# Halo keys and values in one PSUM bank, the norm's summing and turning later in the matmul stream, distance bias masked once on GpSimd and scaled by ScalarE

## The chip, the cores and the metric

One Trainium2 chip, 8 cores, one launch. Each core computes 512 of the 4096 tokens and works without the others. The time is the device time of the slowest core, in microseconds (us). TensorE is called PE, VectorE DVE, ScalarE ACT, GpSimd POOL and SyncE SP, as in the profile.

## The reference, cut to what matters

```python
h = rms_norm(x, norm_g)                       # x (4096, 1024), float32
q, k, v, z_a, u_b, z_b, g_a, g_b = split(h @ w_in)
r, j = arange(128), arange(384)
dist = abs(r[:, None] - (j[None, :] - 128))
mask = (dist <= 128) & valid                  # valid: key inside the sequence
scores = q @ k_window.T * 64 ** -0.5 - 2.0 ** -(head + 1) * dist      # 8 heads
p = softmax(where(mask, scores, -1e30) with a sink logit)
attn = (p @ v_window) * silu(z_a)
pool = per-group linear map of (centred window means of u_b - u_b) * silu(z_b)
merged = sigmoid(g_a) * (attn @ w_branch_a) + sigmoid(g_b) * (pool @ w_branch_b)
out = rms_norm(x + merged @ w_out, final_norm_g)
```

## The kernel before

Every core takes its 512 tokens and a halo of 128 on each side (768 columns, features on the partitions). Products are made in three passes of split float32 (high times high, high times low, low times high), so each weight tile is split into `w_hi` (by ACT, L491) and `w_lo` (by DVE, L717). The input projection is a stream of weight tiles of 128 outputs on PE: first `keys_and_values` for the own tokens and the halo, then `dense` for q0 to q3, za0 to za3, and then the attention steps, gates and output. A `dense` tile is 8 k-steps of three matmuls with 512 columns (L1044 to L1046). The products are made of x times the gain; the norm's factor `rstd` is multiplied in when DVE reads a bank (`read_dense`), so `rstd` has to be known only then.

The order on each engine is the order in the program, and engines wait for each other by semaphores. The factor `rstd` comes by this path: ACT squares the 8 input slices, POOL and DVE add them (L369, L752, L755), ACT and DVE split the sum (L533, L759), PE sums over partitions with 12 small matmuls (`reduce_squares`, L1107 and L1108), DVE makes mean squares (`x_ms`, L773), POOL takes the power -0.5 (`x_rstd`, L374), DVE widens it to 6 x 128 columns (L779), PE transposes that with 6 transposes (`turn_rstd`, L1114), and ACT copies it into `rstd_row` (`keep_rstd`, L537 and L538). Both PE steps stand between k-steps of q0 and q1:

```python
keys_and_values()
dense(("q", 0), range(0, 7))
reduce_squares()
dense(("q", 0), range(7, KD))
dense(("q", 1), range(0, 3))
turn_rstd()
dense(("q", 1), range(3, KD))
```

After `rstd` DVE reads k, v and q0, and then for each q tile: `read_dense`, the split of the weight tile that is three tiles ahead, and `query_lo` (L829), which waits for ACT's `query_hi` (L569). After q0 it also makes `k_lo` (L821), of which ACT copies the two halves (`key_lo_both`, L554). The split on DVE at q1 is that of za0's weights, the one at q2 that of za1's. `turn_v` (L1120) transposes v on PE between q3 and za0.

The distance bias of the 8 heads (`bias`, bf16, 8 x 384 columns) is made by POOL after `x_rstd`: eight scalings of `dist` (L379), two masks of all 3072 columns (L382, L386), a copy of its first block (L392) and the edge mask (L395). DVE reads it first in the attention (`maxima`, L865). `dist` lies in the tile `prod`; ACT takes its absolute value (L529).

Of the kernel before, what the change touches and what calls it, by code (L numbers as in the profile page):

```python
# [20 lines left out]
ALU = mybir.AluOpType  # L21
ACT = mybir.ActivationFunctionType

CORES = 8
P = 128
# [3 lines left out]
NH = 8  # L29
# [2 lines left out]
NG = len(WINDOWS)  # L32
EPS = 1e-6
MASKED = -1e30
T = S // CORES
NB = T // P
KD = D // P
# [29 lines left out]
    if t[0] not in ("mix", "ab", "out"):  # L67
        DENSE += [t, ("u_end", t[1])] if t[0] == "u" else [t]

DENSE_BANK = {t: (6, 7, 4, 5)[i % 4] if t in HEAD_TILES else 6 + i % 2 for i, t in enumerate(DENSE)}  # L70
BEFORE = {t: max((i for i, o in enumerate(DENSE[:n]) if DENSE_BANK[o] == DENSE_BANK[t]), default=None)
          for n, t in enumerate(DENSE)}

# [10 lines left out]
def build(nc, x, x_t, w_in_t, w_ab_t, w_out_t, pool_w, attn_sink, pool_scale, norm_g_t, final_g,  # L84
          edge_mask, edge_counts, out):
    with ExitStack() as ctx:
# [3 lines left out]
        def sem(name):  # L90
            return ctx.enter_context(nc.semaphore(name))
# [73 lines left out]

        bank = [ctx.enter_context(nc.psum_tensor(f"bank{i}", [P, T], F32)) for i in range(8)]
        mix_bank, pv_bank, t_bank = bank[1], bank[2], bank[3:6]
        halo_bank = {"k": bank[0], "v": bank[1]}
        ssq_bank = bank[2][:, 0:8 * NT]

        turned_halo = bank[2][:, HALO:2 * HALO].rearrange("p (b t) -> p b t", b=2)
# [2 lines left out]
        def halo(a):  # L174
            return a.rearrange("p (b t) -> p b t", t=P)[:, 0:NT:NT - 1, :]
# [6 lines left out]
        made = sem("made")  # L182
        const_done = sem("const_done")
        dist_abs = sem("dist_abs")
        ones_done = sem("ones_done")
        xt_in = [sem(f"xt_in{k}") for k in range(KD)]
        early_in = [[sem(f"early_in{w}{half}") for half in range(2)] for w in range(EARLY)]
# [71 lines left out]
        stored = sem("stored")  # L259

        N_CONST = 5
        N_MADE = 17

        def dense_index(t):
            return DENSE.index(t) + 1
# [83 lines left out]
        def _(pool):  # L349
# [20 lines left out]
                                        ALU.add).then_inc(summed_first, 1)  # L370


            pool.wait_ge(x_ms_done, 1)
            nc.gpsimd.tensor_tensor(x_rstd[:, :], x_ms[:, :], minus_half[:, :],  # L374
                                    ALU.pow).then_inc(x_rstd_done, 1)

            pool.wait_ge(dist_abs, 1)
            for hd in range(NH):
                nc.gpsimd.tensor_scalar(bias[:, hd, :], dist, -(2.0 ** -(hd + 1)), 1.0,  # L379
                                        ALU.mult, ALU.mult).then_inc(made, 1)  # L380
            pool.wait_ge(made, 13)
            nc.gpsimd.affine_select(out=bias[:, :, :], in_=bias[:, :, :], compare_op=ALU.is_ge, fill=MASKED,  # L382
                                    base=0, pattern=[[0, NH], [1, 3 * P]], channel_multiplier=-1)\
                     .then_inc(made, 1)
            pool.wait_ge(made, 14)
            nc.gpsimd.affine_select(out=bias[:, :, :], in_=bias[:, :, :], compare_op=ALU.is_ge, fill=MASKED,  # L386
                                    base=2 * P, pattern=[[0, NH], [-1, 3 * P]], channel_multiplier=1)\
                     .then_inc(made, 1)

            pool.wait_ge(made, 15)  # L390
            pool.wait_ge(const_in, 16 * N_CONST)
            nc.gpsimd.tensor_scalar(bias_before[:, :, :], bias[:, :, 0:P], 1.0, 0.0, ALU.mult,  # L392
                                    ALU.add).then_inc(made, 1)
            pool.wait_ge(made, 16)
            nc.gpsimd.tensor_scalar(bias[:, :, 0:P], bias[:, :, 0:P], 1.0, edges[:, 0:1], ALU.mult,  # L395
                                    ALU.add).then_inc(made, 1)

# [84 lines left out]
        def _(act):  # L482
# [57 lines left out]
            def key_hi():  # L540
# [5 lines left out]
                        ins = nc.scalar.activation(k_hi[kv][to, :], k_t[rows, :], ACT.Copy)  # L546
                ins.then_inc(k_hi_done, 1)

            def key_lo_both():

                act.wait_ge(k_lo_done, 1)
                for kv in range(2):
                    rows, to = slice(kv * HD, (kv + 1) * HD), slice((1 - kv) * HD, (2 - kv) * HD)
                    ins = nc.scalar.activation(k_lo[kv][to, :], k_lo[kv][rows, :].bitcast(F32), ACT.Copy)  # L554
                ins.then_inc(k_lo_both, 1)
# [107 lines left out]
            for j in range(4):  # L663
                split(INDEX[("q", j)] + SPLITS)
                if j == 0:
                    key_hi()
                if j == 1:
                    key_lo_both()
                query_hi(j)
            value_hi()  # L670
# [39 lines left out]
        def _(dve):  # L710
            def split(w):

                if w >= NW:
                    return
                n = cols_of(TILES[w][0])
                dve.wait_ge(split_hi, split_count(w))
                nc.vector.tensor_tensor(w_lo[:, w % SPLITS, 0:n], raw[:, w % RAWS, 0:n],  # L717
                                        w_hi[:, w % SPLITS, 0:n].bitcast(F32),
                                        ALU.subtract).then_inc(split_lo, 1)
# [51 lines left out]
            def mean_squares():  # L771
                dve.wait_ge(ss_reduced, 1)
                nc.vector.tensor_scalar(x_ms[:, :], ssq_bank[:, 0:8 * NT:8], 1.0 / D, EPS, ALU.mult,  # L773
                                        ALU.add).then_inc(x_ms_done, 1)
# [7 lines left out]
            def read_dense(t):  # L782

                kind, j = t
                src, rstd = bank[DENSE_BANK[t]][:, :], rstd_row[:, OWN]
                if kind == "u":
                    dve.wait_ge(u_first, j + 1)
                else:
                    dve.wait_ge(tile_done, INDEX[("u", j) if kind == "u_end" else t] + 1)
                if kind in ("k", "v"):  # L790
                    dve.wait_ge(rstd_done, 1)
                    to = k_t if kind == "k" else v_t
                    nc.vector.tensor_tensor(halo(to),
                                            halo_bank[kind][:, 0:HALO].rearrange("p (b t) -> p b t", b=2),
                                            halo(rstd_row[:, :]), ALU.mult)
                    dst = to[:, OWN]
                elif kind == "q":
                    nc.vector.scalar_tensor_tensor(scratch[:, j % 2, :], src, HD ** -0.5, rstd, ALU.mult,
                                                   ALU.mult).then_inc(dense_read, 1)
                    return  # L800
                elif kind == "za":
                    dst = za[:, j, :]
                elif kind == "zb":
                    if j >= 2:
                        dve.wait_ge(po_lo_done, j - 1)
                    dst = zb[:, j % 2, :]
                elif kind in ("u", "u_end"):
                    at = UH if kind == "u_end" else 0
                    dst, src = u[:, j, at:at + UH], src[:, 0:UH]
                    rstd = rstd_row[:, P - EDGE + at:P - EDGE + at + UH]  # L810
                else:
                    if j < 2:
                        dve.wait_ge(pt_done, 3 * UNITS)
                    dst = gate[:, j % 2, "ab".index(kind[1]), :]
                nc.vector.tensor_tensor(dst, src, rstd, ALU.mult).then_inc(dense_read, 1)  # L815
# [156 lines left out]

            split(INDEX[("k", 0)] + SPLITS)
            mean_squares()
            split(INDEX[("v", 0)] + SPLITS)
            widen_rstd()
            read_dense(("k", 0))
            read_dense(("v", 0))
            for j in range(4):
# [61 lines left out]
        def _(pe):  # L1041
# [30 lines left out]
            def keys_and_values():  # L1072


                def own_and_halo(t, k, w_part, h_part, start, stop):
                    stationary = w_part[:, INDEX[t], k * P:(k + 1) * P]
                    nc.tensor.matmul(bank[DENSE_BANK[t]][:, :], stationary, h_part[:, k, OWN], start=start,
                                     stop=stop)
                    return nc.tensor.matmul(halo_bank[t[0]][:, 0:HALO].rearrange("p (b t) -> p b t", b=2),
                                            stationary, halo(h_part[:, k, :]), start=start, stop=stop)  # L1080

                tiles = (("k", 0), ("v", 0))
                for k in range(KD):
                    half, first = k * P // HALF, k * P % HALF == 0
                    pe.wait_ge(h_hi_done, k + 1)
                    for t in tiles:
                        if first:
                            pe.wait_ge(split_hi, EARLY * half + INDEX[t] + 1)
                        own_and_halo(t, k, w_hi, h_hi, k == 0, False)
                    pe.wait_ge(h_lo_done, k + 1)  # L1090
                    for t in tiles:
                        own_and_halo(t, k, w_hi, h_lo, False, False)
                    for t in tiles:
                        if first:
                            pe.wait_ge(split_lo, EARLY * half + INDEX[t] + 1)
                        ins = own_and_halo(t, k, w_lo, h_hi, False, k == KD - 1)
                        if k == KD - 1:
                            ins.then_inc(tile_done, 1)
# [108 lines left out]
                ins = nc.tensor.matmul(bank[4][:, 0:n], ident[:, :], scratch[:, 0, 0:n], start=True, stop=True)  # L1207
            ins.then_inc(warmed, 1)
            keys_and_values()
            dense(("q", 0), range(0, 7))  # L1210
            reduce_squares()
            dense(("q", 0), range(7, KD))
            dense(("q", 1), range(0, 3))
            turn_rstd()
            dense(("q", 1), range(3, KD))
            dense(("q", 2))
            dense(("q", 3))
            turn_v()
# [105 lines left out]
```

## Time and profile before

| what | us |
|---|---|
| median of 3 runs (lowest, highest) | 349.99 (349.90, 350.64) |
| the profiled execution's own time | 349.74 |
| its span, slowest core (core 1) | 348.0 |
| spans of the other cores | 346.5 to 347.9 |
| PE busy in the span of core 1 | 333.6 (96%) |
| DVE, ACT, POOL busy | 217.3, 155.4, 65.2 |

The span runs from the first to the last instruction of a core; the time holds what lies around it too. Busy times are shares of one span and say nothing of which engine the others wait for at a given place.

### The profile page before, as it was taken

The numbers are of one execution on the slowest core, as the hardware profiler recorded it, in microseconds if no ns is written. First come the engines' busy times: TensorE is split into PE (matmuls) and PEld (weight loads), VectorE is DVE, ScalarE is ACT, GpSimd is POOL, SyncE is SP. The second block draws the span as 40 slices with busy tenths as digits, with TensorE's granted clock in tenths as the row PEclk, the third lists the DMA queues.
The fourth block names the chain that finished last, engine by engine and source line by source line (L and its number), as shares of the span: only waits on it lengthen the run. The fifth ranks groups of instructions, "written<-read, shape, count | busy, mean of one in ns | idle before, by whom it ended". The sixth has DMA issues, their size and how long they took to land.

```text
span 348.0 us, 4197 instructions; the slowest of 8 cores (346.5 to 348.0 us)
## 1 busy us (share of the span) xinstructions
PE 333.6 (96%) x1596; PEld 275.6 (79%) x1596; DVE 217.3 (62%) x347; ACT 155.4 (45%) x274; POOL 65.2 (19%) x58
## 2 busy tenths in 40 slices
PE   6999999999999999999999999999999999999991
PEld 3787787889898897988688888888888888888881
DVE  2698699758798989989655435353535353512166
ACT  3593456436668767776352322313132332312142
POOL 1070890000205438066420000000000000000031
PEclk9999999999999999999999999999999999999998
DMA  7971313222001121102374551313232332230015
GB/s 192 273 264 62 121 63 95 93 85 99 8 8 54 62 69 61 66 5 70 113 205 164 175 181 60 122 61 121 69 115 81 101 114 77 110 123 0 0 51 192
DMA packets 12213, 34.67 MB, mean 100 GB/s; under 512 B 2336, under 2 KB 2848, under 8 KB 12192
## 3 DMA queue, kind: packets, MB, share of 16 engines
q1 hardware_dynamic: 12048, 34.39, 30.7%
q8 instruction: 13, 0.21, 0.2%
q14 instruction: 8, 0.07, 0.1%
q10 hardware_dynamic: 144, 0.00, 0.0%
HBM read 32.29 MB, written 2.10 MB: 99 GB/s over the span
## 4 chain that ended last, share of the span: by engine, by line
PE 74%; DVE 14%; DMA 3%; ACT 3%; issue 3%; SPq 1%; POOL 1%; POOLq 0%; DVEq 0%
PE bank L1044 22%; PE bank L1046 22%; PE bank L1045 22%; DMA arena_f<-in_x_t 3%; DVE w_lo L717 3%; PE bank L1152 3%; DVE h_lo L723 2%; PE bank L1137 2%; DVE k_lo L821 1%; PE bank L1139 1%; PE bank L1164 1%; PE bank L1165 1%; DVE u L752 1%; ACT h_hi L496 1%; DVE arena_f L815 1%
## 5 line engine op out<-in xcount | busy, mean ns | idle before, releaser
L1044 PE MATMUL bank<-h_hi,w_hi 128*128 128x512 f32 (+1 forms) x288 | 107.8, 374 | 1.2 <-DVE w_lo L717 1.2
L1046 PE MATMUL bank<-h_hi,w_lo 128*128 128x512 f32 (+1 forms) x288 | 106.7, 370 | 0.0
L1045 PE MATMUL bank<-h_lo,w_hi 128*128 128x512 f32 (+1 forms) x288 | 106.7, 370 | 0.0
L717 DVE TENSOR_TENSOR w_lo<-raw,w_hi 128x1024 fp32r<-128x1024 f32 (+1 forms) x52 | 63.0, 1218 | 52.6 <-ACT w_hi L491 52.6
L1044 PEld LDWEIGHTS bank<-h_hi,w_hi 128*128 128x128 f32 x288 | 54.3, 188 | 11.1 <-DVE w_lo L717 1.9
L1046 PEld LDWEIGHTS bank<-h_hi,w_lo 128*128 128x128 f32 x288 | 54.3, 189 | 9.9
L1045 PEld LDWEIGHTS bank<-h_lo,w_hi 128*128 128x128 f32 x288 | 54.3, 189 | 9.3
L491 ACT ACTIVATE w_hi<-raw 128x1024 fp32r<-128x1024 f32 (+1 forms) x52 | 51.0, 989 | 20.1 <-PE bank L1046 20.1
L473 POOL TENSOR_TENSOR y_rstd<-y_ms,minus_half 128x1 f32<-128x1 f32 x4 | 2.6, 661 | 162.3 <-DVE y_ms L953 162.2
L587 ACT ACTIVATE arena_f<-arena_f 128x512 f32<-128x512 f32 x16 | 10.1, 632 | 45.5 <-DVE arena_f L815 45.5
L815 DVE TENSOR_TENSOR arena_f<-bank,rstd_row 128x512 f32<-128x512 f32 x26 | 17.8, 685 | 18.6 <-PE bank L1046 18.6
L1046 PE MATMUL bank<-w_hi,arena_r 128*128 128x512 f32 x64 | 25.3, 395 | 0.0
L1045 PE MATMUL bank<-w_lo,arena_r 128*128 128x512 f32 x64 | 25.2, 394 | 0.0
L1044 PE MATMUL bank<-w_hi,arena_r 128*128 128x512 f32 x64 | 25.2, 394 | 0.0
L629 ACT ACTIVATE arena_r<-arena_f 128x512 fp32r<-128x512 f32 x8 | 5.1, 632 | 42.5 <-DVE arena_f L937 42.5
L865 DVE CUSTOM_DVE_ANT_0 arena_f<-bank,bias 128x384 f32<-128x384 f32 x32 | 17.1, 553 | 6.6 <-PE bank L1139 6.2
L934 DVE SCALAR_TENSOR_TENSOR arena_f<-arena_f,bank 128x512 f32<-128x512 f32 x16 | 10.3, 683 | 16.1 <-PE bank L1046 16.1
L593 ACT ACTIVATE arena_f<-arena_f,minus_max 128x384 f32<-128x384 f32 x32 | 19.3, 618 | 1.7 <-DVE minus_max L870 1.7
L605 ACT ACTIVATE arena_r<-bank 128x512 fp32r<-128x512 f32 x24 | 12.6, 599 | 9.1 <-PE bank L1152 9.1
L723 DVE SCALAR_TENSOR_TENSOR h_lo<-arena_f,g_col,h_hi 128x768 fp32r<-128x768 f32 x8 | 12.1, 1535 | 6.3 <-ACT h_hi L496 6.3
L892 DVE TENSOR_TENSOR arena_r<-bank,arena_r 128x512 fp32r<-128x512 f32 x24 | 15.0, 679 | 0.3
L1046 PEld LDWEIGHTS bank<-w_hi,arena_r 128*128 128x128 f32 x64 | 12.1, 188 | 2.8
(143 smaller groups left out, 523.7 us busy)
## 6 DMA issues: line engine op xcount, KB each, us to landing
raw<-in_w_in SPq DMA_DIRECT2D x32, 512.0 KB, 3.3
raw<-in_w_ab SPq DMA_DIRECT2D x8, 512.0 KB, 3.6
raw<-in_w_out SPq DMA_DIRECT2D x8, 512.0 KB, 3.3
arena_f<-in_x_t SPq DMA_DIRECT2D x8, 384.0 KB, 11.0
arena_f<-in_x SPq DMA_DIRECT2D x4, 512.0 KB, 5.2
out<-arena_f SPq DMA_DIRECT2D x8, 256.0 KB, 2.1
raw<-in_w_in SPq DMA_DIRECT2D x4, 256.0 KB, 7.0
g_final<-in_final_g SPq DMA_DIRECT2D x1, 512.0 KB, 12.6
```

The costliest lines, as they stand in the source:

```text
L491: nc.scalar.activation(w_hi[:, w % SPLITS, 0:n], raw[:, w % RAWS, 0:n], ACT.Copy).then_inc(split_hi, 1)
L593: nc.scalar.activation(pj, pj, ACT.Exp, bias=minus_max[:, n % 2, j:j + 1], accum_out=row_sum[:, n % 2, j:j + 1])
L605: nc.scalar.activation(pt_hi[kt], t_bank[kt][:, :], ACT.Copy).then_inc(pt_hi_done, 1)
L717: nc.vector.tensor_tensor(w_lo[:, w % SPLITS, 0:n], raw[:, w % RAWS, 0:n], w_hi[:, w % SPLITS, 0:n].bitcast(F32), ALU.subtract).then_inc(s ...
L723: nc.vector.scalar_tensor_tensor(h_lo[:, k, :], xt[:, k, :], g_col[:, k:k + 1], h_hi[:, k, :].bitcast(F32), ALU.mult, ALU.subtract).then_i ...
L815: nc.vector.tensor_tensor(dst, src, rstd, ALU.mult).then_inc(dense_read, 1)
L865: nc.vector.tensor_tensor_reduce(p[:, n % 2, j, :], bank[j % 2][:, 0:3 * P], bias[:, kv * G + j, :], 1.0, -3.0e38, ALU.add, ALU.max, row_m ...
L892: nc.vector.tensor_tensor(pt_lo[kt], t_bank[kt][:, :], pt_hi[kt].bitcast(F32), ALU.subtract).then_inc(pt_lo_done, 1)
L1044: nc.tensor.matmul(dst, a[0], b[0], start=start, stop=False)
L1045: nc.tensor.matmul(dst, a[0], b[1], start=False, stop=False)
L1046: return nc.tensor.matmul(dst, a[1], b[0], start=False, stop=stop)
L1152: ins = nc.tensor.transpose(t_bank[kt][:, j * P:(j + 1) * P], p[:, n % 2, j, kt * P:(kt + 1) * P], ident[:, :])
```

## The change

Four edits, all in the first 55 us of the program:

- The halo products of v go to the second half of the bank that holds those of k (`bank[0]`), and only the first matmul of k starts the accumulation there. `bank[1]` is then free, and the banks of q2 to za3 are given anew (`HEAD_BANKS`).
- `reduce_squares` stands two k-steps later on PE (after the first k-step of q1), `turn_rstd` also two (before the sixth). Four k-steps lie between them, as before.
- On DVE `widen_rstd` stands ahead of the split of weight tile 4 and no longer behind it.
- POOL masks `dist` itself, twice 384 columns of float32, ahead of the power for `x_rstd`. The eight scalings are done by ACT (`scale_distances`, after its split of tile 6, ahead of `key_lo_both`). POOL's copy and edge mask wait for these.

```diff
+FAR = -MASKED * 2.0 ** 8
-DENSE_BANK = {t: (6, 7, 4, 5)[i % 4] if t in HEAD_TILES else 6 + i % 2 for i, t in enumerate(DENSE)}
+HEAD_BANKS = (6, 7, 4, 5, 1, 6, 7, 4, 5, 7)
+DENSE_BANK = {t: HEAD_BANKS[i] if t in HEAD_TILES else 6 + i % 2 for i, t in enumerate(DENSE)}
-        halo_bank = {"k": bank[0], "v": bank[1]}
+        halo_bank = {"k": bank[0][:, 0:HALO], "v": bank[0][:, HALO:2 * HALO]}
...
+            pool.wait_ge(dist_abs, 1)
+            nc.gpsimd.affine_select(out=dist, in_=dist, compare_op=ALU.is_ge, fill=FAR,
+                                    base=0, pattern=[[1, 3 * P]], channel_multiplier=-1)\
+                     .then_inc(made, 1)
+            pool.wait_ge(made, 6)
+            nc.gpsimd.affine_select(out=dist, in_=dist, compare_op=ALU.is_ge, fill=FAR,
+                                    base=2 * P, pattern=[[-1, 3 * P]], channel_multiplier=1)\
+                     .then_inc(made, 1)
+
             pool.wait_ge(x_ms_done, 1)
             nc.gpsimd.tensor_tensor(x_rstd[:, :], x_ms[:, :], minus_half[:, :],
                                     ALU.pow).then_inc(x_rstd_done, 1)
-            pool.wait_ge(dist_abs, 1)
-            for hd in range(NH):
-                nc.gpsimd.tensor_scalar(bias[:, hd, :], dist, -(2.0 ** -(hd + 1)), 1.0,
-                                        ALU.mult, ALU.mult).then_inc(made, 1)
...
-            pool.wait_ge(made, 15)
+            pool.wait_ge(bias_scaled, 1)
             pool.wait_ge(const_in, 16 * N_CONST)
...
+            def scale_distances():
+                act.wait_ge(made, 7)
+                for hd in range(NH):
+                    ins = nc.scalar.activation(bias[:, hd, :], dist, ACT.Copy, scale=-(2.0 ** -(hd + 1)))
+                ins.then_inc(bias_scaled, 1)
...
                 if j == 1:
+                    scale_distances()
                     key_lo_both()
...
             mean_squares()
+            widen_rstd()
             split(INDEX[("v", 0)] + SPLITS)
-            widen_rstd()
...
-                    return nc.tensor.matmul(halo_bank[t[0]][:, 0:HALO].rearrange("p (b t) -> p b t", b=2),
-                                            stationary, halo(h_part[:, k, :]), start=start, stop=stop)
+                    return nc.tensor.matmul(halo_bank[t[0]].rearrange("p (b t) -> p b t", b=2),
+                                            stationary, halo(h_part[:, k, :]), start=start and t[0] == "k",
+                                            stop=stop, skip_group_check=True)
...
-            dense(("q", 0), range(0, 7))
+            dense(("q", 0))
+            dense(("q", 1), range(0, 1))
             reduce_squares()
-            dense(("q", 0), range(7, KD))
-            dense(("q", 1), range(0, 3))
+            dense(("q", 1), range(1, 5))
             turn_rstd()
-            dense(("q", 1), range(3, KD))
+            dense(("q", 1), range(5, KD))
```

POOL's queue before, from the third addition of squares on (`scratch`) to the edge mask:

```order
L369 TENSOR_TENSOR scratch<-scratch,rstd_row 128x768
L374 TENSOR_TENSOR x_rstd<-x_ms,minus_half 128x6
L379 TENSOR_SCALAR bias<-prod 128x384 x8
L382 AFFINE_SELECT bias<-bias 128x3072
L386 AFFINE_SELECT bias<-bias 128x3072
L392 TENSOR_SCALAR bias_before<-bias 128x1024
L395 TENSOR_SCALAR bias<-bias,edges 128x8x128
```

The same stretch of the changed kernel, whose lines are numbered by its own file:

```order
L372 TENSOR_TENSOR scratch<-scratch,rstd_row 128x768
L377 AFFINE_SELECT prod<-prod 128x384
L381 AFFINE_SELECT prod<-prod 128x384
L386 TENSOR_TENSOR x_rstd<-x_ms,minus_half 128x6
L391 TENSOR_SCALAR bias_before<-bias 128x1024
L394 TENSOR_SCALAR bias<-bias,edges 128x8x128
```

The two masks are an eighth as wide and stand ahead of the power; the scalings are gone from this queue. ACT has them now, between its split of tile 6 and the copies of `k_lo`:

```order
L545 ACTIVATE arena_r<-arena_f 64x768 x4
L575 ACTIVATE qa<-scratch 64x512 x2
L490 ACTIVATE w_hi<-raw 128x1024
L552 ACTIVATE bias<-prod 128x384 x8
L560 ACTIVATE k_lo<-k_lo 64x768 x2
L575 ACTIVATE qa<-scratch 64x512 x2
L490 ACTIVATE w_hi<-raw 128x1024
```

The rows around L552 stood in this order before, without it. On DVE the copy that widens `x_rstd` has changed places with a weight split; this is the queue of the changed kernel from the mean squares on (before, L717 stood between `x_ms` and the copy):

```order
L724 TENSOR_TENSOR w_lo<-raw,w_hi 128x1024
L780 TENSOR_SCALAR x_ms<-bank 128x6
L786 COPY u<-x_rstd 128x768
L724 TENSOR_TENSOR w_lo<-raw,w_hi 128x1024
L800 TENSOR_TENSOR arena_f<-bank,rstd_row 128x2x128
```

## Rows read from the trace of the kernel before

**Rows 1.** Spans and granted clocks of all cores, two of them

```profile
core 1: 348.0 us, clock 0.996
core 6: 347.9 us, clock 0.997
```

**Rows 2.** PE of core 1 in time: start, length, instruction, idle before

```profile
32.41 0.40 PE L1046 MATMUL bank<-h_hi,w_lo 128*128 128x512 f32 x1
33.24 0.27 PE L1107 MATMUL bank<-ones_r,arena_r 128*128 128x8 f32 x1 [0.44 <-DVE arena_r L759]
...
34.60 0.48 PE L1044 MATMUL bank<-h_hi,w_hi 128*128 128x512 f32 x1
...
37.25 0.40 PE L1046 MATMUL bank<-h_hi,w_lo 128*128 128x512 f32 x1
38.44 0.87 PE L1114 MATMUL bank<-ident,u 128*128 128x128 f32 x6 [0.79 <-DVE u L779]
...
55.39 0.50 PE L1044 MATMUL bank<-h_hi,w_hi 128*128 128x512 f32 x1 [0.78 <-DVE w_lo L717]
```

**Rows 3.** PE's longest later wait in core 1: total, times, longest

```profile
PE bank L1137 <- DVE row_max L865: 1.4, 2, 1.1
```

**Rows 4.** PE of core 6 in time

```profile
36.68 0.40 PE L1046 MATMUL bank<-h_hi,w_lo 128*128 128x512 f32 x1
37.70 0.87 PE L1114 MATMUL bank<-ident,u 128*128 128x128 f32 x6 [0.62 <-DVE u L779]
...
54.69 0.50 PE L1044 MATMUL bank<-h_hi,w_hi 128*128 128x512 f32 x1 [0.81 <-DVE w_lo L717]
```

**Rows 5.** POOL of core 1 in time

```profile
1.25 0.29 POOL L354 TENSOR_SCALAR_AFFINE_SELECT ident<-ident 128x128 f32<-128x128 f32 x1 [0.24 <-POOL minus_half L352]
...
35.20 2.26 POOL L374 TENSOR_TENSOR x_rstd<-x_ms,minus_half 128x6 f32<-128x6 f32 x1 [9.83 <-DVE x_ms L773]
37.46 4.59 POOL L379 TENSOR_SCALAR bias<-prod 128x384 bf16<-128x384 f32 x8
42.20 2.81 POOL L382 TENSOR_SCALAR_AFFINE_SELECT bias<-bias 128x3072 bf16<-128x3072 bf16 x1
45.15 3.59 POOL L386 TENSOR_SCALAR_AFFINE_SELECT bias<-bias 128x3072 bf16<-128x3072 bf16 x1
```

**Rows 6.** DVE of core 1 in time

```profile
34.97 0.16 DVE L773 TENSOR_SCALAR x_ms<-bank 128x6 f32<-128x6 f32 x1
35.04 1.22 DVE L717 TENSOR_TENSOR w_lo<-raw,w_hi 128x1024 fp32r<-128x1024 f32 x1
37.50 0.88 DVE L779 COPY u<-x_rstd 128x768 f32<-128x768 f32 x1 [1.25 <-POOL x_rstd L374]
...
42.79 3.29 DVE L717 TENSOR_TENSOR w_lo<-raw,w_hi 128x1024 fp32r<-128x1024 f32 x1
46.00 5.25 DVE L821 TENSOR_TENSOR k_lo<-arena_f,arena_r 64x768 fp32r<-64x768 f32 x2
...
54.12 1.22 DVE L717 TENSOR_TENSOR w_lo<-raw,w_hi 128x1024 fp32r<-128x1024 f32 x1
...
57.57 1.22 DVE L717 TENSOR_TENSOR w_lo<-raw,w_hi 128x1024 fp32r<-128x1024 f32 x1
```

**Rows 7.** The power at the kernel's end: min/median/max ns, first and last start

```profile
L473 POOL TENSOR_TENSOR y_rstd<-y_ms,minus_half x4: 548/552/991, 334.4 to 343.0; 128x1 f32<-128x1 f32 x4
```

**Rows 8.** ACT of core 1 in time

```profile
26.16 0.51 ACT L529 ACTIVATE prod<-prod 128x384 f32<-128x384 f32 x1
...
46.12 1.06 ACT L491 ACTIVATE w_hi<-raw 128x1024 fp32r<-128x1024 f32 x1
51.29 1.71 ACT L554 ACTIVATE k_lo<-k_lo 64x768 fp32r<-64x768 f32 x2 [4.12 <-DVE k_lo L821]
54.24 1.27 ACT L569 ACTIVATE qa<-scratch 64x512 fp32r<-64x512 f32 x2 [1.24 <-DVE scratch L798]
```

**Rows 9.** Core 7 from 33 to 39 us: busy of PE, PEld, DVE, ACT, POOL, then PE's granted clock (1.00 is 2.4 GHz)

```profile
33.00:39.00 6.00, 6.00 (x30) 4.99 (x29) 3.48 (x5) 0.47 (x1) 4.33 (x5) 0.72 0.52 141
```

More of the change, by code:

```diff
@@ L184, in build @@
         dist_abs = sem("dist_abs")
+        bias_scaled = sem("bias_scaled")
         ones_done = sem("ones_done")
@@ L261, in build @@
         N_CONST = 5
-        N_MADE = 17
+        N_MADE = 9
         def dense_index(t):
@@ L375, in _ @@
                                     ALU.pow).then_inc(x_rstd_done, 1)
-            pool.wait_ge(dist_abs, 1)
-            for hd in range(NH):
-                nc.gpsimd.tensor_scalar(bias[:, hd, :], dist, -(2.0 ** -(hd + 1)), 1.0,
-                                        ALU.mult, ALU.mult).then_inc(made, 1)
[L381 to L388, printed above, removed]
-            pool.wait_ge(made, 15)
+            pool.wait_ge(bias_scaled, 1)
             pool.wait_ge(const_in, 16 * N_CONST)
@@ L393, in _ @@
                                     ALU.add).then_inc(made, 1)
-            pool.wait_ge(made, 16)
+            pool.wait_ge(made, 8)
             nc.gpsimd.tensor_scalar(bias[:, :, 0:P], bias[:, :, 0:P], 1.0, edges[:, 0:1], ALU.mult,
@@ L793, in read_dense @@
                     nc.vector.tensor_tensor(halo(to),
-                                            halo_bank[kind][:, 0:HALO].rearrange("p (b t) -> p b t", b=2),
+                                            halo_bank[kind].rearrange("p (b t) -> p b t", b=2),
                                             halo(rstd_row[:, :]), ALU.mult)
```

## The prediction

> **What bounds the kernel now.** I read the spans of the cores first, because the time is that of the slowest: core 1 with 348.0 us and core 6 with 347.9 [rows 1] end together, so a gain counts only as far as both have it. PE is at 2.4 GHz there almost throughout (clock 0.996 and 0.997) and computes without pause for most of the span, so the question is which of its few pauses the change touches. In the timeline of PE in core 1 there are three in the first 56 us [rows 2]: 0.44 us ahead of `reduce_squares`, waiting for the sum that DVE splits; 0.79 ahead of `turn_rstd`, for the copy that DVE widens; 0.78 ahead of za0, for that tile's `w_lo`. What a pause really costs is seen in the starts. Between 34.60 and 37.25 lie 11 steps of one matmul, 0.24 us each. The reduction starts 0.83 after the last matmul and could have started 0.24 after it: 0.59 lost. The turn starts 1.19 after: 0.95 lost. Both are 0.15 more than the idle time shown, so I count za0's as 0.93. Core 1 can win 2.47 us. Core 6 has no pause at the reduction; its turn starts 1.02 after the last matmul [rows 4], 0.78 lost, and za0 0.81 + 0.15 = 0.96: it can win 1.74. PE's later waits, 1.4 us for the maxima [rows 3], arise inside the attention loop, where DVE follows PE; they move along with it and stay.
>
> **Who makes these waits.** The timelines of POOL and DVE side by side tell it. A weight split on DVE takes 1.22 us at 35.04 and 54.12, but 3.29 at 42.79 [rows 6], while POOL's first mask runs from 42.20 to 45.01 [rows 5]: the split ends 1.07 us after the mask. POOL's second mask does the same work in 3.59 instead of 2.81; it starts while that split runs, which ends 0.9 us later. The two take turns, each waiting for the other's whole instruction, and `k_lo` behind them takes 5.25. That is why `w_lo` of za0 comes late (54.12 + 1.22). The same pattern is in the power at 35.20: DVE's split of 35.04 to 36.26 covers its first 1.06 us.
>
> **The parts of the change.**
>
> *Masks on the small tile.* ACT's absolute value ends at 26.67 [rows 8], so POOL's two masks of 384 columns now fall into DVE's chain of sums, each holding it up once. Price of one: between 0.29 (128 columns of float32) and 2.81 (3072 columns) [rows 5]; on the line through these it is 0.51, and being near the first I take 0.5. DVE's split sum, ready at 33.24, comes at up to 34.2. PE, with two more k-steps (6 x 0.24) ahead of the reduction, arrives at 32.65 + 1.4 = 34.05. So core 1 waits 0 to 0.2 instead of 0.59.
>
> *Reduction to turn.* On DVE a split of 1.2 us stands ahead of `x_ms`, which so comes 1.0 later too, at 36.0 instead of 34.97 [rows 6]. Now the split behind it is gone and DVE waits empty for the power. I take the power at 2.26 - 1.06 = 1.2, with 0.05 for the change of hands 1.25 us. Its bounds are 0.55, what one column takes alone instead of six [rows 7], and the full 2.26 [rows 5]. Then 36.1 + 0.1 + 1.25 = 37.5, widening 0.88 [rows 6] gives 38.4, and the turn can start at 38.45. PE leaves the reduction (1.36 long, 33.24 to 34.60) at about 35.5 and does its four k-steps, 2.8 us, until 38.3 [rows 2]. The wait is 0 to 0.2, against 0.95. In core 6, where the reduction waits for PE alone, x_ms comes 1.4 later with PE, and the turn 1.0 earlier against it: its 0.78 goes whole.
>
> The Trainium skill, SBUF — State Buffer (section SBUF: two separate sides), says that DVE with two SBUF inputs and POOL take a shared pair of ports by an exclusive lock for the whole instruction. By the power's row at its face the turn's wait would stay and the time would be 348.9; by that rule the power of the changed kernel is the 1.25 of this sum, and the sum is 348.1. The masks' rows agree with the rule (3.59 against 2.81).
>
> *The split moved behind the widening.* Its 1.2 us fit into the time in which DVE waits for PE's turn and ACT's copies (the widening ended at 38.38 before, and `keep_rstd` needs the turn of 38.44 [rows 2] and then about 1.2 us more). It feeds q2, due at about 41.1 (38.4, the turn's 0.6 and three k-steps). Without that cover it would cost at most 1.2 on the read of k, which nobody waits for: q2 goes to bank 1, free now. This is what the shared halo bank buys; its matmuls are the same in number and width, so they cost nothing.
>
> *No big masks.* DVE loses no 2.1 us at 42.79 and about 3.5 at `k_lo`. After the read of k at about 41.4 ACT makes four copies of 64x768, 0.86 each as in its row of 51.29 [rows 8], until 44.8. DVE then needs about 0.9 for each of the two of `k_lo` (768 columns, as the widening), 2.2 for `query_lo` and the next read (57.57 - 55.34, the same two steps one tile on [rows 6]) and 1.2 for the split: 50.0. PE wants it at 55.39 - 2.3 = 53.1. The wait of 0.93 goes, with 3 us to spare. POOL's copy and edge mask still follow, after ACT, when DVE is idle.
>
> *The eight scalings on ACT.* They begin at 46.12 + 1.06 = 47.2 [rows 8], in what was a wait of 4.12 us for `k_lo`. One costs between 0.51 (same 384 columns) and 0.86 (half of 1.71, 768 columns); I take 0.51, the same width. They end at 51.3, as `key_lo_both` did start (51.29). From there to the end of za1's split, 57.57 + 1.22 = 58.79 [rows 6], there were 7.5 us, but 1.24 of that ACT waited for DVE's read of q1 [rows 8], which is early now: 6.3. So za1's weights are ready at 57.6; PE wants them one tile (24 x 0.235 = 5.6) after 52.9, at 58.5. It fits with 0.9 to spare, which is the tightest place of the change.
>
> **Sum.** Core 1: 348.0 - 2.47 + 0.3 (what may stay at reduction and turn) = 345.8. Core 6: 347.9 - 1.74 = 346.16, now the slowest. The profiled execution took 349.74 with a span of 348.0, so 1.74 lies around it; the median of the runs is 0.25 above it. 346.16 + 1.74 + 0.25 gives **348.1 us**, 1.9 less than 349.99.
>
> **The rivals.**
>
> - *The power keeps its 2.26 us.* For it: six columns against one could cost that. Against: the covered 1.06 us. Core 6 keeps its 0.78 and wins only at za0: 346.9, a time of 348.9.
> - *ACT becomes the bound before za1.* Above 0.63 us per scaling PE waits there; at 0.86 they end at 54.1, the weights are ready at 60.4, PE waits 1.9 and the gain is gone: about 350.0. Against: the row of equal width says 0.51.
> - *PE's clock falls.* Core 7 ran from 33 to 39 us at a mean of 0.72 [rows 9], partly at 1.2 GHz, behind the reduction and its 12 tiny matmuls. That took 28% of 6 us, 1.7 us, most of which its waits at turn and za0 would have taken anyway. Those waits are gone now, so on core 6 it would cost all of it: 347.9, a time of 349.6. For it: the tiny matmuls stay. Against: the pause ahead of them goes, and core 6 did not fall.
> - *Slower: the masks hold up the chain of sums.* If a mask's price is not by its columns and each takes DVE toward 2.81 us, the sum comes 5.6 late, PE is covered for 0.8 of it and waits 4.8 at the reduction: 348.0 - 2.5 + 4.8 = 350.3 in core 1, a time of 352.3. It decides from 1.6 us per mask on. Against: the 0.29 row.
>
> **Chances and range.** The forecast 0.72 (own range 347.3 to 348.7); the power 0.11; ACT 0.05, half of it still faster; the clock 0.08, a quarter of it faster; slower 0.04. Changes of under 0.2%, 0.7 us, can't be told from none, so faster means below 349.3: 0.72 + 0.11 + 0.03 = 0.86, same 0.10, slower 0.04. The range of 347.2 to 349.2 holds the forecast and the power's case, 0.83.
>
> **What would show it.** In the changed kernel's profile: no or under 0.2 us of wait ahead of the reduction, the turn and za0; the power at 1.2 to 1.3 us; the weight split ahead of `k_lo` at 1.2; two masks of about 0.5 before `x_rstd`; eight ACT rows of about 0.5 that end near 51; no wait ahead of za1; core 6 the slowest at 346.2. A new wait ahead of za1, a power of 2.26, or a granted clock of 0.7 between 33 and 39 us in the slowest core would show the prediction wrong.

## The result, and the profile after

| kernel | median of the runs (lowest to highest) | ratio to before (95% interval) |
|---|---|---|
| before | 350.10 (349.90 to 350.64), 5 runs | |
| changed | 352.46 (350.75 to 354.15), 5 runs | 1.0065 (1.0045 to 1.0084) |

The change makes the kernel 2.4 us slower, where 1.9 us faster was forecast, and it is less steady: its runs lie 3.4 us apart, those of before 0.7. Six of the executions timed for this document, five of the kernel before and one with the old banks below, took 362.6 us or more at a lower granted clock in some cores, and are left out of every median and ratio. The profiled execution is the fastest of its runs, with 350.75 us and a span of 348.9 in core 4. These are PE's waits there (us in total, times, longest):

```profile
PE bank L1051 <- DVE w_lo L724: 2.4, 2, 2.0
PE bank L1215 <- POOL ident L357: 1.6, 1, 1.6
PE bank L1084 <- ACT h_hi L495: 1.5, 2, 1.1
PE bank L1145 <- DVE row_max L872: 1.3, 2, 1.1
```

The waits ahead of the reduction, the turn and za0 [rows 2] are gone. In their place stands one of 2.0 us for `w_lo` in a `dense` tile. The timeline of PE in core 4 tells which:

```profile
32.75 0.40 PE L1053 MATMUL bank<-h_hi,w_lo 128*128 128x512 f32 x1
35.17 0.51 PE L1051 MATMUL bank<-h_hi,w_hi 128*128 128x512 f32 x1 [2.02 <-DVE w_lo L724]
...
35.98 0.17 PE L1115 MATMUL bank<-ones_r,arena_r 128*128 128x8 f32 x1
...
38.38 0.63 PE L1053 MATMUL bank<-h_hi,w_lo 128*128 128x512 f32 x1
...
39.66 0.63 PE L1053 MATMUL bank<-h_hi,w_lo 128*128 128x512 f32 x1
...
41.68 0.82 PE L1122 MATMUL bank<-ident,u 128*128 128x128 f32 x6
```

It is q1's first k-step, the one that now stands ahead of the reduction (L1115). The cores 0, 3 and 6 wait 2.0 us there too. In the cores 1, 2, 5 and 7, whose granted clock was 0.80 to 0.88 in the first 14 us, PE arrives later and waits 0, 1.5, 0.4 and 0.8. The rows of DVE in core 4 show what PE waits for:

```profile
32.30 0.96 DVE L766 TENSOR_TENSOR arena_r<-scratch,arena_r 128x768 fp32r<-128x768 f32 x1 [0.91 <-ACT arena_r L532]
...
33.90 1.22 DVE L724 TENSOR_TENSOR w_lo<-raw,w_hi 128x1024 fp32r<-128x1024 f32 x1
37.55 0.17 DVE L780 TENSOR_SCALAR x_ms<-bank 128x6 f32<-128x6 f32 x1 [2.44 <-PE bank L1116]
39.19 0.56 DVE L786 COPY u<-x_rstd 128x768 f32<-128x768 f32 x1 [1.47 <-POOL x_rstd L386]
...
51.99 1.22 DVE L724 TENSOR_TENSOR w_lo<-raw,w_hi 128x1024 fp32r<-128x1024 f32 x1
```

The split of q1's weights (33.90 to 35.1) stands in DVE's queue behind the split of the sum (32.30). The sum that the reduction needs was ready at 33.3, and the reduction still started at 35.98, because a k-step that stands ahead of it on PE waited. Before, in core 1, this split ran at 33.83 for 1.23 us as well, and PE came to q1 after the reduction, at about 35.3, when the split had ended:

```profile
33.83 1.23 DVE L717 TENSOR_TENSOR w_lo<-raw,w_hi 128x1024 fp32r<-128x1024 f32 x1
```

The second loss is in the clock. In the timeline of PE the starts of three matmuls apart are 1.28 us between 38.38 and 39.66, 0.43 each instead of 0.23. The stages of core 4 (busy of PE, PEld, DVE, ACT, POOL, then the granted clock) show it:

```profile
33.00:36.00 3.00, 0.98 (x5) 0.69 (x5) 2.08 (x5) 1.16 (x2) 0.00 (x0) 1.00 0.00 0
36.00:39.00 3.00, 3.00 (x17) 2.71 (x16) 0.17 (x1) 0.00 (x0) 1.20 (x1) 0.68 0.51 175
39.00:42.00 3.00, 3.00 (x13) 2.35 (x12) 1.70 (x2) 0.00 (x0) 0.15 (x1) 0.75 0.11 15
```

After the pause and the twelve tiny matmuls PE ran at 1.2 GHz for a while: (0.32 + 0.25) x 3 = 1.7 us lost. In this execution two cores fell there, 2 and 4. That is no more than before, where cores 4 and 7 did (core 7 in [rows 9]), but this execution is the fastest of the five, and the others are known only by their spans and mean clocks. The mean granted clock of all cores in the five runs is 0.987. In the 21 runs of the kernel before that the first comparison below holds, it is 0.993. The difference is about 2 us of a span (an estimate, 0.006 x 348). These means also hold the low clock that some cores have at the start of the program.

Core 6 of the changed kernel has the pause (2.03 us) and no fall, and a span of 348.5. Without the pause's 2.2 it would be at 346.3, near the 346.16 of the prediction. That is weak evidence, since the same core of the kernel before ran from 346.0 to 349.1 in different executions.

Three more readings. POOL of core 4, whose rows answer to [rows 5]:

```profile
26.47 0.88 POOL L377 TENSOR_SCALAR_AFFINE_SELECT prod<-prod 128x384 f32<-128x384 f32 x1 [1.44 <-ACT prod L528]
27.49 1.03 POOL L381 TENSOR_SCALAR_AFFINE_SELECT prod<-prod 128x384 f32<-128x384 f32 x1
37.80 1.35 POOL L386 TENSOR_TENSOR x_rstd<-x_ms,minus_half 128x6 f32<-128x6 f32 x1 [9.28 <-DVE x_ms L780]
53.77 1.04 POOL L391 TENSOR_SCALAR bias_before<-bias 128x1024 bf16<-128x1024 bf16 x1 [14.62 <-ACT bias L552]
```

The power takes 1.35 us instead of 2.26, and the masks 0.88 and 1.03. And ACT's scalings:

```profile
50.27 3.40 ACT L552 ACTIVATE bias<-prod 128x384 bf16<-128x384 f32 x8
```

They take 3.40 us for all eight, and no wait follows at za1.

### The profile page after: what moved, and what is told of

Its sections match the earlier page's. It is cut to its first block, busy times and chain, and to the rows that moved or that the text cites. A ratio compares the mean times of both kernels' runs of the same rounds, so it can differ in the third digit from the quotient of the medians.

```text
span 348.9 us, 4196 instructions; the slowest of 8 cores (345.6 to 348.9 us)
## 1 busy us (share of the span) xinstructions
PE 334.2 (96%) x1596; PEld 275.6 (79%) x1596; DVE 211.4 (61%) x347; ACT 158.7 (46%) x282; POOL 54.4 (16%) x50
## 4 chain that ended last, share of the span: by engine, by line
PE 80%; DVE 9%; DMA 3%; issue 3%; ACT 3%; SPq 1%; POOLq 0%; DVEq 0%; POOL 0%
PE bank L1051 24%; PE bank L1053 23%; PE bank L1052 23%; DMA arena_f<-in_x_t 3%; PE bank L1160 3%; DVE h_lo L730 2%; PE bank L1145 2%; DVE w_lo L724 2%; PE bank L1147 1%; PE bank L1172 1%; PE bank L1173 1%; DVE u L759 1%; ACT h_hi L495 1%; DVE arena_f L893 1%; DVE arena_f L955 1%
## 5 line engine op out<-in xcount | busy, mean ns | idle before, releaser
L724 DVE TENSOR_TENSOR w_lo<-raw,w_hi 128x1024 fp32r<-128x1024 f32 (+1 forms) x52 | 61.0, 1179 | 52.7 <-ACT w_hi L490 52.7
```

## The experiments

Each was timed beside runs of the kernel before on the same chip; the ratios are to those runs. In the diffs a minus line is that of the kernel named as its base.

**PE's old order in the changed kernel.**

```diff
-            dense(("q", 0))
-            dense(("q", 1), range(0, 1))
+            dense(("q", 0), range(0, 7))
             reduce_squares()
-            dense(("q", 1), range(1, 5))
+            dense(("q", 0), range(7, KD))
+            dense(("q", 1), range(0, 3))
             turn_rstd()
-            dense(("q", 1), range(5, KD))
+            dense(("q", 1), range(3, KD))
```

> The changed kernel with PE's order of before (reduction after seven k-steps of q0, turn after three of q1); masks, scalings, banks and the widening stay changed. Theory: q1's first step, moved ahead of the reduction, waits 2.0 us for q1's low weights, whose split stands behind the sum in DVE's queue; nothing else of the change is bad. Then this kernel has no wait ahead of q1, 0.9 to 1.0 us at the reduction (the masks), none at the turn and at za0, and takes 348.2 to 348.8, with a spread of the runs under 1 us. Rival (the shared halo bank, the new banks or the masks are to blame): it stays at 350.5 or more.

Measured: 349.89 us (349.24 to 350.33), ratio 0.9988 (0.9978 to 0.9998). The wait at q1 and most of the spread are gone, so in the changed kernel the move on PE is what cost the time. The forecast of this run missed by 1.1 us. Its slowest core, 2, waits at the reduction and then falls to 1.2 GHz:

```profile
PE bank L1115 <- DVE arena_r L766: 0.9, 1, 0.9
```

```profile
33.00:36.00 3.00, 2.27 (x15) 2.13 (x16) 2.58 (x6) 1.57 (x2) 0.31 (x1) 0.92 0.00 0
36.00:39.00 3.00, 3.00 (x8) 2.32 (x8) 1.69 (x2) 0.00 (x0) 1.04 (x1) 0.51 0.52 175
```

That is (0.08 + 0.49) x 3 = 1.7 us. Core 1 fell too and has 347.0; the six cores without a fall have 344.5 to 346.3. A wait of 0.9 us ahead of the tiny matmuls, with the falls behind it, thus eats much of the gain of the other edits.

**The move on PE alone, in the kernel before.** The diff is the front's last piece, put on the kernel before.

> The kernel before with only the move of reduction and turn on PE. Theory: q1's first step waits 1.6 to 1.8 us for its low weights, the reduction comes 2.5 us later, the wait at the turn stays near 0.8 and that at za0 too: 351.5 to 353 us, the runs spread over 2 us or more. Rival (halo bank, banks or masks to blame): 350.1, as before.

Measured: 353.03 us (352.32 to 354.18), ratio 1.0079 (1.0060 to 1.0097). This edit alone costs 2.9 us. In core 1 `w_lo` is waited for three times, 3.9 us in total. The longest of these is at za0, and the one at q1 is 1.6, as expected:

```profile
PE bank L1044 <- DVE w_lo L717: 3.9, 3, 1.9
34.88 0.51 PE L1044 MATMUL bank<-h_hi,w_hi 128*128 128x512 f32 x1 [1.60 <-DVE w_lo L717]
57.55 0.50 PE L1044 MATMUL bank<-h_hi,w_hi 128*128 128x512 f32 x1 [1.86 <-DVE w_lo L717]
```

That za0's wait would stay near 0.8 was a miss: it grew by 1.1 us in this core. So the 2.9 us are not the wait at q1 alone. The clock fell as well, in cores 2, 3 and 7 behind the reduction and in cores 0 and 1 behind za0's wait.

**Early split of q1's weights in the changed kernel.** On ACT ahead of the copy of the sum, on DVE ahead of the sum's low part.

```diff
-            sum_hi()
             split(INDEX[("k", 0)] + SPLITS)
+            sum_hi()
...
+            split(INDEX[("k", 0)] + SPLITS)
             sum_lo()
...
-            split(INDEX[("k", 0)] + SPLITS)
             mean_squares()
```

> The changed kernel with the split of q1's weights put ahead of the split of the sum, on ACT and on DVE. Theory: q1's weights are ready at about 33, no wait ahead of q1, under 0.3 us at the reduction and the turn, none at za0; 347.8 to 348.4 us, spread under 1 us. Rival (something else delays PE or lets its clock fall): 350 or more.

Measured: 347.84 us (347.34 to 348.59), ratio 0.9932 (0.9918 to 0.9945): the fastest kernel of this study, faster than the kernel before and the changed one, and 0.3 us from what was forecast for the change as it is. In its core 1 DVE fills with the split the 0.9 us in which it waited for ACT, and neither the reduction nor the turn has a wait on PE:

```profile
30.55 0.96 DVE L762 TENSOR_TENSOR scratch<-scratch,u 128x768 f32<-128x768 f32 x1
31.42 1.22 DVE L724 TENSOR_TENSOR w_lo<-raw,w_hi 128x1024 fp32r<-128x1024 f32 x1
32.56 0.95 DVE L766 TENSOR_TENSOR arena_r<-scratch,arena_r 128x768 fp32r<-128x768 f32 x1
```

```profile
33.77 0.17 PE L1115 MATMUL bank<-ones_r,arena_r 128*128 128x8 f32 x1
...
37.89 0.82 PE L1122 MATMUL bank<-ident,u 128*128 128x128 f32 x6
```

**Filler matmuls in place of the pause.** Into the changed kernel.

```diff
             dense(("q", 0))
+            for _ in range(8):
+                nc.tensor.matmul(bank[3][:, :], h_hi[:, 0, 0:P], h_hi[:, 0, OWN], start=True, stop=True)
             dense(("q", 1), range(0, 1))
```

> The changed kernel with eight matmuls of 512 columns more on PE, into a bank not yet in use, between q0 and q1's first step; their result is not used. PE then works through most of the 2.0 us in which it waits for q1's weights. Theory (the spread from 350.75 to 354.15 is PE's clock falling to 1.2 GHz behind the pause and the tiny matmuls): granted clock 1.0 from 30 to 45 us on nearly all cores, the runs within 0.8 us, median 349.8 to 350.6. Rival (the tiny matmuls alone let it fall, or the spread has another source): spread over 2 us and a median of 352 or more.

Measured: 349.43 us (348.96 to 350.11), ratio 0.9982 (0.9972 to 0.9993). In core 3 the fillers stand in the pause:

```profile
32.91 0.39 PE L1053 MATMUL bank<-h_hi,w_lo 128*128 128x512 f32 x1
33.14 2.00 PE L1220 MATMUL bank<-h_hi 128*128 128x512 f32 x8
35.33 0.50 PE L1051 MATMUL bank<-h_hi,w_hi 128*128 128x512 f32 x1 [0.20 <-DVE w_lo L724]
```

q1 starts 2.42 us after the last matmul of q0, exactly as in core 4 of the changed kernel (32.75 to 35.17), and still the kernel is 3.0 us faster than the changed one, and steady. From 28 to 56 us the granted clock is 1.00 in all eight cores. So the loss divides: 352.46 - 349.43 = 3.0 us by the clock, 349.43 - 347.84 = 1.6 us by the wait itself. These are times of the slowest of eight cores, which is often one that fell. Over all cores and runs the mean spans are 348.4 (changed), 346.9 (filler) and 344.8 (early split), so for an average core the clock costs 1.5 us and the wait 2.1. No trace shows a core that loses 3.0 by the clock behind the reduction; one fall there costs 1.7.

**The reduction one k-step later instead of two, in the changed kernel.**

```diff
             dense(("q", 0))
-            dense(("q", 1), range(0, 1))
             reduce_squares()
-            dense(("q", 1), range(1, 5))
+            dense(("q", 1), range(0, 4))
             turn_rstd()
-            dense(("q", 1), range(5, KD))
+            dense(("q", 1), range(4, KD))
```

> The changed kernel with the reduction straight after q0 and the turn after four k-steps of q1, so one k-step later than before instead of two. Theory: q1's weights are ready 0.3 to 0.5 us after PE has left the reduction, so q1 waits 0 to 0.5 us instead of 2.0, the reduction 0.2 to 0.4 us, the turn and za0 nothing: 348.3 to 349.3 us. Rival (the moved reduction itself costs the time, wherever it stands): over 350.5.

Measured: 349.53 us (348.13 to 350.31), ratio 0.9979 (0.9966 to 0.9993), a little above the forecast. The waits in its slowest core, 1, are small, 0.2 at the reduction and 0.4 at q1 (the other 0.4 of the row is an old one at 173 us), but the clock fell there and in cores 0 and 7:

```profile
PE bank L1051 <- DVE w_lo L724: 0.8, 2, 0.4
PE bank L1115 <- DVE arena_r L766: 0.2, 1, 0.2
```

**The old banks, with early split.**

```diff
-HEAD_BANKS = (6, 7, 4, 5, 1, 6, 7, 4, 5, 7)
+HEAD_BANKS = (6, 7, 4, 5, 6, 7, 4, 5, 6, 7)
...
-        halo_bank = {"k": bank[0][:, 0:HALO], "v": bank[0][:, HALO:2 * HALO]}
+        halo_bank = {"k": bank[0][:, 0:HALO], "v": bank[1][:, 0:HALO]}
...
-                                            stationary, halo(h_part[:, k, :]), start=start and t[0] == "k",
+                                            stationary, halo(h_part[:, k, :]), start=start,
```

> The kernel with the early split of q1's weights and everything of the change but its banks: halo keys and values in two banks again, and the banks of q2 to za3 as before, so that q2 waits for DVE's read of k. Theory (the shared bank only spares q2 that wait): a wait of 0 to 0.5 us ahead of q2, 347.8 to 348.5 us. Rival (the shared halo bank slows PE): faster than 347.5 us.

Measured: 347.92 us (347.36 to 349.06), ratio 0.9944 (0.9926 to 0.9961), against 0.9932 with the shared bank: no difference that can be told, and no wait at q2 in any core.

**The widening in its old place, with early split.**

```diff
             mean_squares()
-            widen_rstd()
             split(INDEX[("v", 0)] + SPLITS)
+            widen_rstd()
```

> The kernel with the early split of q1's weights and everything of the change but the place of the widening, which stands behind the split of tile 4 again. Theory (POOL's power waits for that split's ports): the power takes 2.2 to 2.3 us instead of 1.35, the turn waits 0.6 to 1.0 us, 348.4 to 349.1 us. Rival (the power's length has another cause): power of 1.35 us and 347.8 us.

Measured: 347.88 us (347.75 to 348.44), ratio 0.9942 (0.9930 to 0.9955). The time forecast for it was too high. The power is as predicted, and the turn waits, but 0.36 us only, because the widening takes 0.56 us instead of 0.88 [rows 6]. These rows are of its core 1, POOL, DVE and PE:

```profile
34.51 2.25 POOL L386 TENSOR_TENSOR x_rstd<-x_ms,minus_half 128x6 f32<-128x6 f32 x1 [7.85 <-DVE x_ms L781]
```

```profile
34.34 1.22 DVE L724 TENSOR_TENSOR w_lo<-raw,w_hi 128x1024 fp32r<-128x1024 f32 x1
36.80 0.56 DVE L787 COPY u<-x_rstd 128x768 f32<-128x768 f32 x1 [1.24 <-POOL x_rstd L386]
```

```profile
37.41 0.88 PE L1122 MATMUL bank<-ident,u 128*128 128x128 f32 x6 [0.36 <-DVE u L787]
```

**Masks and scalings alone, in the kernel before.** Only the edits of POOL's queue and `scale_distances`.

> The kernel before with only the masks on the small tile and the scalings on ACT. Theory: the wait ahead of za0 goes (0.93 us), the masks make the wait at the reduction 0.9 instead of 0.44 us, the turn waits 0.8 as before: 349.4 to 350.2 us, with some cores' clock falling behind the longer wait. Rival (the masks and scalings are what made the change slower): over 351 us.

Measured: 349.46 us (348.84 to 349.90), ratio 0.9983 (0.9972 to 0.9993), as expected. The wait at za0 is gone in all cores, and core 0 fell to 1.2 GHz behind a wait of 0.84 at the reduction. In its core 7 these are the others:

```profile
PE bank L1113 <- DVE arena_r L765: 0.9, 1, 0.9
PE bank L1120 <- DVE u L785: 0.5, 1, 0.5
```

**Early split alone, in the kernel before.** The diff is that of the early split above.

> The kernel before with only the split of q1's weights ahead of the split of the sum, on ACT and DVE. Theory (the early split only takes away a wait that the moved k-step made, and before no such wait was there): the reduction starts 0.3 us later, the rest stays: 349.9 to 350.6 us. Rival (the early split is a gain of its own, and the 2.3 us of the kernel with it are not the change's): under 349 us.

Measured: 350.33 us (349.56 to 351.00), ratio 1.0003 (0.9992 to 1.0013): no gain of its own.

**Move on PE and early split, in the kernel before.**

> The kernel before with the move of reduction and turn on PE and the early split of q1's weights, but with bias, banks and widening as before. Theory: no wait at q1 and the reduction, 0.6 to 1.0 us at the turn (power of 2.26 us), and ahead of za0 a wait of 1.0 to 2.0 us, since DVE's late stretch behind POOL's big masks stays while PE comes earlier: 349.4 to 350.2 us. Rival (the gain of the kernel with all edits comes from move and early split alone): under 348.5 us.

Measured: 351.92 us (350.82 to 352.78), ratio 1.0051 (1.0033 to 1.0070). The wait at za0 came as expected, 1.85 us, but the time is 1.7 us above the forecast, for behind that wait and the six transposes of v the clock falls too, in five of the eight cores (core 7 is shown), at (0.35 + 0.21) x 3 = 1.7 us:

```profile
52.00:55.00 3.00, 1.83 (x12) 1.32 (x10) 2.96 (x4) 1.74 (x3) 0.53 (x1) 1.00 0.00 0
55.00:58.00 3.00, 2.32 (x6) 1.86 (x7) 2.75 (x5) 1.87 (x4) 0.00 (x0) 0.65 0.46 135
58.00:61.00 3.00, 3.00 (x12) 2.42 (x11) 2.75 (x4) 2.29 (x3) 0.00 (x0) 0.79 0.40 124
```

Of the kernel with all edits and the early split (347.84) this one lacks only the new banks, the place of the widening, and the masks and scalings. The first two made no difference when each was put back. So it is the masks and scalings, which take away the wait at za0, without which the move does not pay.

## Why the prediction was wrong

- **The step that failed** is the sentence on the masks: "PE, with two more k-steps (6 x 0.24) ahead of the reduction, arrives at 32.65 + 1.4 = 34.05." It counted the moved k-step of q1 as three matmuls and left out the wait that comes with it. A tile's first k-step waits for that tile's `w_lo`, and q1's was made behind the sum. From the rows of before it would have come out: the split ends at about 35.0 (`x_ms`, behind it on DVE, starts at 34.97), plus what the masks delay it, and PE wants it at about 33.4 (32.65 and one k-step). That is a wait of 1.6 us or more where none was; 2.0 was measured. The early split removes this one thing and took the kernel to 347.84.
- **The rest of the sum** held in total. The prediction gave core 1 a gain of 2.2 us and core 6 one of 1.74. The mean span of all cores is 347.2 in the 21 runs before and 344.8 with the early split, 2.4 less. That the time came so near 348.1 is partly luck: core 6, which was to be the slowest at 346.16, has 343.4 in the profile of the early split, and the slowest is core 4 with 346.8, whose clock was 0.82 in the first 14 us.
- **The clock** was a rival with a chance of 0.08, argued down because "the pause ahead of them goes". The pause grew to 2.0 us in four cores instead, and the filler shows that the clock costs 3.0 us of the median. The rival's price of 1.7 us for a fall was right, but its time was added up wrong (347.9 + 1.74 + 0.25 is 349.9 and not 349.6), and it looked at core 7 alone, where core 4 had fallen before as well. With the early split no profiled core falls between 28 and 56 us. The chance of "faster" was added up a little low too (0.72 + 0.11 + 0.025 + 0.02 is 0.875); neither slip changes the forecast.
- **The rival for a slower kernel** named the wrong cause. It had the masks hold up the chain of sums. They took 0.88 and 1.03 us instead of 0.5 each, but held DVE up by only 0.3 and 0.1: the two additions beside them took 1.25 and 1.07 us instead of 0.94 and 0.96. With PE's old order the wait at the reduction grew from 0.44 to 0.86.
- **The power** fell to 1.35 us (1.25 predicted), and putting the widening back brings 2.25 back. It counts for less than was put on it: once POOL's scalings no longer stand beside the widening, the widening takes 0.56, PE stands idle ahead of the turn for 0.36 us with the full power and not for 0.79, and old place and new give the same time (347.88 and 347.84).
- **za0's wait** went as predicted, its split starting at 51.99 in core 4 with PE there at 56.15. The masks and scalings alone give 0.6 us of the 0.93, since they lengthen the wait at the reduction.
- **ACT's scalings** took 0.43 us each, not 0.51, and nothing waited at za1, as predicted.
- **The shared bank** was said to spare q2 a wait for the read of k. With the old banks there is none either: it is worth nothing measurable here.

## What to carry to other kernels

A piece of work that is moved ahead of a synchronising step brings its own waits with it: list what each moved instruction waits for, and on the engine that makes it, what stands ahead of that in the queue. Here two edits of one line each (the same split, 1.2 us, into a hole of 0.9 us in DVE's queue) turn a loss of 2.4 us into a gain of 2.3 us. And price a pause of PE that comes just before tiny matmuls at more than its length, in each core, because the slowest of eight sets the time.

## What the runs showed of the hardware that was not expected

- PE's clock fell to 1.2 GHz in some cores and not in others of the same execution with the same pause. Behind the reduction, 12 matmuls of 8 columns, it fell with pauses of 0.47 us (2 of 8 cores before), 0.9 us (2 of 8 with PE's old order) and 1.5 and 2.0 us (2 of 8 in the changed kernel, where three others with 2.0 us did not fall); behind six transposes and a pause of 1.85 us it fell in 5 of 8. Each fall that was worked out here cost 1.7 us. In the profiled executions of the filler, the early split, the old banks and the widening in its old place, 32 cores in all, the same 12 matmuls stand with no pause above 0.4 us near them, and none fell between 28 and 56 us. What decides between two cores with the same pause is not shown.
- The copy that widens 6 values to 768 columns took 0.88 us with POOL's scalings starting beside it [rows 5, 6], and 0.56 in every kernel without them. The Trainium skill, SBUF — State Buffer (section SBUF: two separate sides), lets a DVE instruction in a two-port mode and a POOL instruction hold the shared ports only in turn; the 0.88 against 0.56 agrees with that, though no run here shows which mode the copy used.
